# Moving the broadcast loads of the running sums from SyncE's DMA queue to ScalarE's

### What is the reference?

```python
def ssd_chunked(x, dt, a, bm, cm):
    acum = jnp.cumsum(jnp.moveaxis(dt * a, 2, -1), axis=-1)
    xdt = x * dt[..., None]
    lower = jnp.tril(jnp.ones((CHUNK, CHUNK), dtype=bool))
    seg = acum[..., :, None] - acum[..., None, :]
    decay = jnp.exp(jnp.where(lower, seg, -jnp.inf))
    cb = jnp.einsum('bclgn,bcsgn->bcgls', cm, bm)
    y_diag = jnp.einsum('bcgrls,bcsgrp->bclgrp', cb[:, :, :, None] * decay, xdt)
    ...

y_fwd = ssd_chunked(xs, dt[:, :, 0], a[0], bm, cm)
y_bwd = flip(ssd_chunked(flip(xs), flip(dt[:, :, 1]), a[1], flip(bm), flip(cm)))
y = y_fwd + y_bwd + d_skip * xs
y = rms_norm(y * jax.nn.silu(z), ssm_norm) @ w_br_ssm
```

### What does the change do?

The function that issues a group's two loads moves, with the same waits, from SyncE's program to ScalarE's, where the issues stand between its activations. The places in the order are new: SyncE had them between weight units, ScalarE has them after `read_z(0)`, after `read_tile(1, 5)`, after `silu(2, 2)` and after `unit("z", 3, 0)`.

```diff
@@ sync_program
-    def load_sums(g):
-
-        sp.wait_ge(sem["sums_stored"], 16)
-        if g:
-            sp.wait_ge(sem["m_ready"], g)
-        for way in range(2):
-            r0 = way * SSMH + g * GH
-            sp.dma_start(m.fb[:, way], dram["sums"][r0:r0 + GH, :].partition_broadcast(P)).then_inc(sem["fb_landed"], 16)
-
...
     store_sums()
     unit("z", 1, 1)
-    load_sums(0)
     unit("z", 1, 0)
     unit("x", 2, 0)
     unit("wb", 0, 1)
     unit("x", 2, 1)
     unit("wb", 0, 0)
-    load_sums(1)
     unit("z", 2, 0)
...
     unit("x", 3, 1)
-    load_sums(2)
     unit("wb", 1, 1)
...
     unit("gate", 0, 0)
-    load_sums(3)
     unit("gate", 0, 1)
@@ scalar_program
+    def load_sums(g):
+
+        act.wait_ge(sem["sums_stored"], 16)
+        if g:
+            act.wait_ge(sem["m_ready"], g)
+        for way in range(2):
+            r0 = way * SSMH + g * GH
+            act.dma_start(m.fb[:, way], dram["sums"][r0:r0 + GH, :].partition_broadcast(P)).then_inc(sem["fb_landed"], 16)
...
     read_z(0)
+    load_sums(0)
     unit("bc", 1)
...
     read_tile(1, 5)
+    load_sums(1)
     unit("x", 2, 0)
...
     silu(2, 2)
+    load_sums(2)
     unit("x", 3, 0)
...
     unit("z", 3, 0)
+    load_sums(3)
     read_tile(3, 3)
     unit("z", 3, 1)
```

More of the change, by code:

```diff
@@ L1228, in tensor_program, with scalar_program @@
     down(10)
-def scalar_program(act, m, sem, w, x_landed):
+def scalar_program(act, m, sem, w, x_landed, dram):
     ps = m.ps
@@ L2690, in _ @@
         def _(act):
-            scalar_program(act, m, sem, w, x_landed)
+            scalar_program(act, m, sem, w, x_landed, dram)
         @block.vector
```

### What did one profiled run look like?

One profiled execution on the slowest core, in us unless ns is written; L12 is line 12 of the kernel. 1 busy time (PEld: TensorE's weight loads), 2 busy tenths in 40 slices (PEclk: granted clock), 3 DMA queues, 4 the chain that ended last, 5 costly groups with the idle time before them and its releaser, 6 DMA issues.

```text
span 521.0 us, 6728 instructions; the slowest of 8 cores (514.3 to 521.0 us)
## 1 busy us (share of the span) xinstructions
PE 490.6 (94%) x2593; PEld 404.3 (78%) x2593; DVE 428.6 (82%) x477; ACT 349.6 (67%) x419; POOL 78.7 (15%) x78
## 2 busy tenths in 40 slices
PE   2899999899999999999999899999999989999995
PEld 2888887677777867888887688787889767888884
DVE  2689978698999969997998998697845878888985
ACT  3777877454676476656678868655776677777773
POOL 0113002353714135315400000000000000000000
PEclk9999999999999999999999999999999998999999
DMA  7955986609371961668599719489999999999911
GB/s 219 333 162 145 236 243 147 180 8 288 127 230 77 164 239 56 215 195 222 205 297 366 264 62 297 165 268 316 314 228 303 333 339 338 338 341 297 339 81 42
DMA packets 18672, 117.47 MB, mean 225 GB/s; under 512 B 2192, under 2 KB 2640, under 8 KB 5968
## 3 DMA queue, kind: packets, MB, share of 16 engines
q1 hardware_dynamic: 18640, 117.03, 71.3%
HBM read 116.47 MB, written 0.56 MB: 225 GB/s over the span
## 4 chain that ended last, share of the span: by engine, by line
PE 62%; DMA 17%; DVE 11%; ACT 5%; issue 2%; POOL 1%; SPq 1%; DVEq 0%; ACTq 0%
PE ps L378 18%; PE ps L382 17%; PE ps L381 17%; DMA work<-sums_dram 5%; DMA ring<-w_all_dram 5%; DVE ring L360 4%; DMA tokens<-w_all_dram 4%; DVE work L2076 2%; DMA late<-mem_dram 2%; ACT w_hi L354 1%; DMA work<-x_all_dram 1%; DVE work L2094 1%; PE ps L855 1%; PE ps L870 1%; PE ps L692 1%
## 5 line engine op out<-in xcount | busy, mean ns | idle before, releaser
L360 DVE TENSOR_TENSOR ring<-ring,w_hi 128x2048 fp32r<-128x2048 f32 x69 | 159.8, 2323 | 20.9 <-ACT w_hi L354 20.5
L354 ACT ACTIVATE w_hi<-ring 128x2048 fp32r<-128x2048 f32 x69 | 132.1, 1917 | 56.9 <-DMA ring<-w_all_dram 32.6
L378 PE MATMUL ps<-tokens,w_hi 128*128 128x512 f32 (+2 forms) x288 | 102.3, 355 | 4.1 <-DVE ring L360 2.2
L381 PE MATMUL ps<-tokens,w_hi 128*128 128x512 f32 (+2 forms) x288 | 98.6, 342 | 0.0
L382 PE MATMUL ps<-tokens,ring 128*128 128x512 f32 (+2 forms) x272 | 94.4, 347 | 0.0
L2076 DVE SCALAR_TENSOR_TENSOR work<-work,taps,work 128x512 f32<-128x512 f32 (+1 forms) x96 | 75.5, 787 | 5.2 <-POOL work L1863 1.0
L1235 ACT ACTIVATE work<-ps 128x512 f32<-128x512 f32 (+3 forms) x88 | 47.3, 552 | 45.0 <-PE ps L382 20.2
L378 PE MATMUL ps<-w_hi,work 128*128 128x512 f32 x164 | 66.2, 404 | 1.1 <-DVE work L1974 1.0
L378 PEld LDWEIGHTS ps<-tokens,w_hi 128*128 128x128 f32 x288 | 54.8, 190 | 14.1 <-issue 4.1
L382 PE MATMUL ps<-w_hi,work 128*128 128x512 f32 x164 | 65.0, 397 | 0.0
L381 PEld LDWEIGHTS ps<-tokens,w_hi 128*128 128x128 f32 x288 | 54.9, 190 | 7.1 <-issue 1.0
(11 more groups left out here) (210 smaller groups left out, 826.1 us busy)
## 6 DMA issues: line engine op xcount, KB each, us to landing
ring<-w_all_dram SPq DMA_DIRECT2D x69, 1024.0 KB, 8.5
late<-w_all_dram SPq DMA_DIRECT2D x14, 1024.0 KB, 10.8
tokens<-w_all_dram SPq DMA_DIRECT2D x11, 1024.0 KB, 12.3
work<-sums_dram SPq DMA_DIRECT2D x8, 512.0 KB, 11.2
work<-w_all_dram SPq DMA_DIRECT2D x4, 1024.0 KB, 16.5
work<-x_all_dram SPq DMA_DIRECT2D x4, 512.0 KB, 8.5
ring<-w_all_dram SPq DMA_DIRECT2D x2, 512.0 KB, 9.4
late<-g_ssm_dram SPq DMA_DIRECT2D x1, 1024.0 KB, 11.7
```

Of the source, the lines that this page charges most:

```text
L354: act.activation(m.w_hi[:, u % NR_HI], m.raw[SLOT[u]], ACT.Copy).then_inc(sem["w_hi_ready"], 1)
L360: dve.tensor_tensor(m.w_lo[SLOT[u]], m.raw[SLOT[u]], m.w_hi[:, u % NR_HI].bitcast(F32), ALU.subtract).then_inc(sem["w_lo_dve"], 1)
L378: mm = pe.matmul(out, l_hi, r_hi, start=start, stop=False)
L381: pe.matmul(out, l_hi, r_lo, start=False, stop=False)
```

### How fast was the old version?

| | |
|---|---|
| median of 3 runs | 522.68 us (522.66 to 524.4) |
| the profiled execution's own time | 522.81 us |
| its span, slowest core (core 4) | 521.0 us (cores 514.3 to 521.0) |
| TensorE matmul busy | 490.6 us, 94% |
| VectorE busy | 428.6 us, 82% |
| ScalarE busy | 349.6 us, 67% |
| GpSimd busy | 78.7 us, 15% |
| sums loads: number, size, median time to landing | 8, 512 KB, 11.2 us |
| ring weights: number, size, median time to landing | 69, 1 MB, 8.5 us |

### Did it help?

New time over old: 1.022, so slower.

Timed beside the kernel before (522.7 to 526.7 us), the changed kernel is slower: ratio 1.022, 95% interval 1.0174 to 1.0266 (535.62, 535.71 and 537.43 us for the new kernel). The profile is of one of those four (551.32 us, span 549.5 us on core 5), so the rows are taken from core 0, which lies on the other die (539.7 us, mean clock 0.980; before 520.4 us and 0.998).

What follows compares the result with a forecast made beforehand. TensorE was taken to set the pace, able to regain at most its own waits of 4.1 us. 522.7 - 2 (waits) + 1 (ScalarE's block and the sharing) = 521.7 us, range 518.5 to 525.5 us.

Steps and rivals of the forecast that it cites:

- Where TensorE stands: 60 to 280 us: TensorE sets the pace; gain at most its waits, 2.5 + 1.6 = 4.1 us, half counted, 2 us.
- The first load shares the engines with the same bytes as before and gains perhaps 2 us: First group's sums load: transfer engines carry the same bytes as before, so it gains perhaps 2 us.
- The second queue lands the third load 5 to 8 us sooner, which empties VectorE's second wait: Third load, issued about 2 us earlier on its own queue: lands 5 to 8 us sooner, emptying VectorE's 3.3 us wait.
- ScalarE's block and the sharing of the engines with weights: 1 us: ScalarE waiting in order for the sums buffer, plus weights sharing transfer engines with the sums: together +1 us.
- The second load's block: ScalarE at the second load: blocked 1 us, listed in the strongest way to the other side.
- the result banks: Near the fourth load: tile read some 4 us later; one or two may reach TensorE through the two result banks.
- Perhaps 1 us: ScalarE's 26.6 us wait for weights: sharing transfer engines with the sums makes perhaps 1 us more felt.
- Eight issues, 3 us of ScalarE, mostly within its idle time: Sums issues on ScalarE: eight at about 0.38 us, 3 us in all, mostly within its idle time.
- The strongest way to the other side: Blocks at second, third, fourth load (1, 2, 6 us) delay weights' high parts and bank reads: 3 us net, 525.7 us.

### Why was the prediction wrong?

The forecast was 521.7 us against 522.7 before, no clear change, with a range up to 525.5 us. The kernel became 2.2% slower, 535.6 to 537.4 us. The main cause is two costs of the same move. Transfers from ScalarE's queue went beside weights that used to stand behind them or ahead of them, and either the sums or the weights came late; and ScalarE stood at loads whose buffer was still in use. TensorE stood still for 4.6 and 4.8 us (means of the cores) by the first of these, on six cores for 1.6 us by the second, and its clock fell. With all four loads still on ScalarE, but the weights behind z(1, 1) held back until the first load had landed and the later loads placed where their buffer was free, the ratio was 0.9981 (0.9942 to 1.0021) instead of 1.022.

- **Where TensorE stands: right as a description, wrong as a bound.** It was said that TensorE sets the pace and can win back at most its own waits of 4.1 us. That bounds a gain. No such bound holds for the loss, and a TensorE with hardly any idle time has no room for a delay: two new waits of 4.6 and 4.8 us (means of the cores) appeared.
- **"The first load shares the engines with the same bytes as before and gains perhaps 2 us": this step failed.** In one queue the load stood behind the unit z(1, 1) and ahead of z(1, 0). In two queues SyncE no longer waited for the sums to be stored, and z(1, 0) was issued 0.8 us ahead of the load (80.75 us against 81.58) instead of 1.5 us behind it. On core 0 the load landed 16.15 us after its issue instead of 11.61, and GpSimd's shift started at 96.1 us instead of 92.4 (means). What the sums lost z(1, 0) won: ScalarE on core 0 waited 1.92 us for it instead of 6.80, which shortened no wait of TensorE. The first load alone on ScalarE cost 0.73% (ratio 1.0042 to 1.0104); with z(1, 0), and x(2, 0) behind it, held back, the shift started at 90.9 us, and the cores with a clock above 0.96 took 518.8 us, as before the change (518.5).

The queues of core 0 from 76 to 100 us, after the change (packets, MB, share of 16 engines), with q1 as SyncE's and q10 as ScalarE's:

```profile
q1 hardware_dynamic: 576, 3.65, 46.1%
q10 hardware_dynamic: 288, 1.05, 11.3%
```

An estimate from these rows: a packet of weights takes 0.461 * 24 * 16 / 576 = 0.31 us, one of sums 0.113 * 24 * 16 / 288 = 0.15 us, and the sums have 288 / 16 = 18 packets on each of 16 transfer engines, one weight unit of 1.05 MB about 576 * 1.05 / 3.65 / 16 = 10. Behind one unit that is 10 * 0.31 + 18 * 0.15 = 5.8 us, alternating one to one with weights 18 * (0.31 + 0.15) = 8.3 us: 2.5 us later, where the mean shift moved by 3.7 us. Behind both units it would be 20 * 0.31 + 18 * 0.15 = 8.9 us, so the total doesn't tell alternating from standing behind both; the packets do. On core 0, from 88 to 91 us and then from 92 to 96 us:

```profile
q1 hardware_dynamic: 74, 0.61, 52.5%
q10 hardware_dynamic: 71, 0.29, 29.4%
...
q10 hardware_dynamic: 109, 0.39, 23.4%
```

The Trainium skill, page DMA: Bandwidth & Descriptors, section Queues, rings and completion order, states that each of the transfer engines goes round robin between the queues it has work for, a packet at a time. The trace agrees from 88 to 91 us, with 74 packets of weights and 71 of sums.

From 92 to 96 us the sums were alone and still took only 23.4% of the engines, though x(2, 0) had been issued at 88.72 us; cores 2, 5 and 7 show the like. With the weights held back the sums took 78.9% on core 0 from 85 to 88 us. So sharing the transfer engines is a part of the late landing; what kept the sums slow behind it is not shown. That the weights issued around the load were the cause is shown by holding them back.

- **"The second queue lands the third load 5 to 8 us sooner, which empties VectorE's second wait": right, but worth nothing.** On core 4 the third load landed 5.6 us after its issue instead of 12.6 (medians of its two transfers), with the last two loads alone on ScalarE. GpSimd no longer waited for the third load's sums. But with these two loads at places where they don't block, the ratio was 1.0018 (0.9968 to 1.0068): TensorE hadn't been waiting for them.
- **"ScalarE's block and the sharing of the engines with weights: 1 us": mis-sized.** The lengths of the blocks, given as 2 and 6 us for the third and fourth load, were near the measured 3.5 and 7. Their price was not: these two loads alone on ScalarE took 529.0 and 532.8 us where the kernel before took 525.8, 1.0% (0.1 to 1.95). There the third load's block reached TensorE as 1.9 to 2.4 us on all cores, through a turned tile (a transposed block) that ScalarE copies, not through the result banks as was said. The second load's block, which the forecast had as 1 us, was at most 0.3 us in the changed kernel, where ScalarE came late to it; with the first load back in SyncE's queue it was up to 3 us and reached TensorE as 1.8 to 2.6 us on six of eight cores. The fourth, twice as long, shows no wait of TensorE at all. "Perhaps 1 us" for late weights was 12.0 us of ScalarE's waiting for a single unit on core 0, where it had been 4.95, and up to 6.9 us of TensorE's.
- **That lateness has two parts, and the forecast had neither.** The unit, wb(0, 0), was issued at 123.9 us instead of 117.3, since the first standstill let the ring's buffers free later, and ScalarE could read it 14.3 us after the issue instead of 9.7 (means of the cores). With the first load back in SyncE's queue the issue was in time (117.2 us) and the reading 12.2 us behind it; with the first load alone on ScalarE the issue was late (122.4 us) and the reading 8.4 us behind it. TensorE's wait for the z result passed 2 us on two cores in the one kernel and on none in the other, so the second standstill is mostly the two parts together.
- **"Eight issues, 3 us of ScalarE, mostly within its idle time": near.** On core 0 of the changed kernel they took 1.97, 0.81, 0.81 and 1.09 us in pairs, 4.7 us, and all eight on ScalarE with both costs taken away left no loss (0.9981).
- **The fall of the clock had no term.** On core 0 TensorE's granted clock, as a share of full speed, was 0.73 in the 10 us with the first standstill and 0.66 behind the second, with 1.00 in both before. A level of 0.5 is 1.2 GHz and 1.0 is 2.4 GHz, so such a mean is a stretch with part at either level. The fall followed standstills of 6.5 and 6.9 us, but also one of 1.9 us, with only the last two loads on ScalarE.
- **The strongest way to the other side named the right engine and too small a sum.** It had the blocks delay a TensorE without slack, for 525.7 us. With the blocks taken away from two loads 0.85% came back; the first load's late landing, where the forecast had a gain, was another 0.7%. The parts measured one at a time, 0.73% for the first load and 1.06% for the other three, add up to 1.8%. The rest, to 2.2%, lies inside the intervals, and the parts don't simply add: the second standstill is longer behind the first, and the second load's block is there only without it.

### What carries over to other kernels?

One queue is also an order: a small transfer that must land next is guarded by it from the prefetches that stand behind it, and a second queue takes that away even though no byte is added. Before a load moves to a compute engine, look up in its timeline whether what it waits for is already done where the issue will stand; if not, here one place later cost nothing and the earlier one cost 1%. When TensorE has no idle time, price a delay by the wait it would make plus the slower clock behind it, not by the idle time that is left to win.

### What did the runs show of the hardware that was not expected?

A wait of TensorE of 1.9 us was followed by a slower clock on some cores: with the last two loads on ScalarE, core 4 was granted 0.74 from 165 to 170 us and 0.58 from 170 to 175 us, while core 0, with the same wait of 1.9 us, kept 1.00. The same wait thus has different prices on different cores.

Two issues of sums took about 1.0 us on four cores of the changed kernel and 2.0 to 2.1 us on the other four, and the first shift started at 93.5 to 95.7 us on the former and at 97.4 to 98.2 on the latter. With the first load alone on ScalarE the cores part in the same way (1.1 us and 91.9 to 94.5; 2.0 to 2.3 us and 96.8 to 99.0). The difference in the issue is 1 us, that in the start 3 to 4 us; no run shows what sets either.

In six of twelve executions of the kernel before in one series (525.8 us in the other six), cores 0 and 1 or cores 2 and 3 (once all four) had a mean clock of 0.90 to 0.94, and these cores took 532 to 552 us. With the first load alone on ScalarE and z(1, 0) held back, cores 2 and 3 were granted 0.81 from 78 us to past 230 us, with TensorE busy throughout the 28 us ahead of the fall.
